# The merge gates of a hybrid encoder layer by 2x2 block products, with all branch products behind them

## What was changed

The first two blocks of each gate are made as before, as four whole gate jobs. For each of the six other blocks, the two gates' blocks of the same index form a pair: a 2x2 block product (2 blocks of output channels and 2 halves of input channels; 2 halves of input channels and 2 halves of tokens) is made of seven products of 12 matmuls with 7 additions behind them, in place of two jobs of 48. The sums of the rows are made once, on DVE and POOL, and split on ACT and DVE; four sums of the weights of each pair are made on POOL. All gates are stored to a DRAM tensor and loaded again. Then all sixteen branch jobs follow in a row, with the branch rows of GLA in the place of h in `hT_parts`.

The core of the diff:

```diff
-JOBS = 2 * KD
-OUT0 = MERGE0 + 2 * JOBS
+WHOLE = [(0, 0), (0, 1), (1, 0), (1, 1)]
+PAIRS = KD - 2
+PRODUCTS = 7
+Y0 = MERGE0 + len(WHOLE)
+OUT0 = Y0 + 2 * KD
...
+SUM_COUNT = {1: 1, 4: 2, 2: 3, 6: 4}
+SUM_SLOT = {1: 0, 2: 1, 4: 2, 6: 3}
+LAST_SUM = {1: 5, 2: 1, 3: 2, 4: 3, 5: 6, 6: 7}
+W_ORDER = ((2, 3, 4, 0, 1, 5, 6), (0, 1, 2, 3, 4, 5, 6))
...
+def product_bank(p, j):
+    return (PRODUCTS * p + j + 6) % 8
...
+    g_dram = nc.dram_tensor("gates_T", (2, KD, P, S), F32, kind="Internal").ap()
...
+            def store_gate(b, i, slot):
+                sp.dma_start(g_dram[b, i], stage[:, slot, :]).then_inc(g_out[slot].sem, 16)
+            def load_pair(p):
+                if p == 0:
+                    sp.wait_ge(d_lo_ok, Y0)
+                else:
+                    sp.wait_ge(s_lo_ok.sem, s_lo_ok.at(PRODUCTS * p))
+                for n, c in enumerate((C_GA, C_GB)):
+                    slot = d_raw[:, n, :].rearrange("p (a c) -> p a c", a=KD)
+                    for i in (0, 4):
+                        sp.dma_start(slot[:, i:i + 4, :],
+                                     w_in_k[:, i:i + 4, c + (p + 2) * P:c + (p + 3) * P]).then_inc(pair_in.sem, 16)
+            def load_gate(m):
+                if m >= 2:
+                    if m - 2 < KD:
+                        sp.wait_ge(y_ev, m - 1)
+                    else:
+                        sp.wait_ge(m_ok, m - 1 - KD)
+                sp.dma_start(sg[:, m % 2, :], g_dram[m // KD, m % KD]).then_inc(sg_in[m % 2].sem, 16)
+            for n, (b, i) in enumerate(WHOLE):
+                load_job(b, 0, i, MERGE0 + n)
             sp.wait_ge(oa_out, 16 * (GH - 1))
             sp.wait_ge(o_ev, GH * NT)
-            sp.dma_start(mT[:, 0:6, :], oa_dram[0:6].rearrange("k p s -> p k s")).then_inc(oa_back, 16)
+            for k in range(KD // 2):
+                sp.dma_start(hT_again[:, k, :], h_dram[k]).then_inc(t_in[k].sem, 16)
             store_oa(GH - 1)
+            for n in range(2):
+                sp.wait_ge(g_ev, n + 1)
+                store_gate(*WHOLE[n], n)
+            load_pair(0)
+            for n in range(2, 4):
+                sp.wait_ge(g_ev, n + 1)
+                store_gate(*WHOLE[n], n - 2)
             sp.wait_ge(oa_out, 16 * GH)
-            sp.dma_start(mT[:, 6:8, :], oa_dram[6:8].rearrange("k p s -> p k s")).then_inc(oa_back, 16)
-            load_jobs(0, 4, JOBS)
+            sp.wait_ge(t_lo_ok.sem, t_lo_ok.at(2 * KD))
+            sp.dma_start(mT, oa_dram.rearrange("k p s -> p k s")).then_inc(oa_back, 16)
+            for p in range(PAIRS):
+                if p + 1 < PAIRS:
+                    load_pair(p + 1)
+                else:
+                    sp.wait_ge(s_lo_ok.sem, s_lo_ok.at(PRODUCTS * PAIRS))
+                    for m in range(2):
+                        load_job(0, 1, m, Y0 + m)
+                sp.wait_ge(s_sig.sem, s_sig.at(4 * p + 3))
+                store_gate(1, p + 2, 1)
+                sp.wait_ge(s_sig.sem, s_sig.at(4 * p + 4))
+                store_gate(0, p + 2, 0)
+            for j in range(2):
+                sp.wait_ge(g_out[j].sem, g_out[j].at(16 * KD))
+            sp.wait_ge(prod_mm.sem, prod_mm.at(PRODUCTS * PAIRS))
+            sp.wait_ge(u_ok.sem, u_ok.at(SUMS * PAIRS))
+            load_gate(0)
+            load_gate(1)
             sp.wait_ge(ob_out, 32 * MH)
-            sp.wait_ge(z_mm, 2 * GH)
-            load_stage(0, 2)
-            load_jobs(1, 0, 3)
-            load_stage(2, 4)
-            load_jobs(1, 3, 4)
-            load_stage(4, 6)
-            load_jobs(1, 4, 5)
-            load_stage(6, KD)
-            load_jobs(1, 5, JOBS)
+            load_stage(0)
+            load_stage(1)
+            for m in range(2 * KD):
+                if m + 2 < 2 * KD:
+                    load_job((m + 2) // KD, 1, (m + 2) % KD, Y0 + m + 2)
+                    load_gate(m + 2)
+                if 2 <= m + 2 < KD:
+                    load_stage(m + 2)
...
+                pool.tensor_tensor(t_whole(2, k), t_whole(2, k), t_whole(3, k), ALU.subtract).then_inc(t4_ok.sem, 1)
+            pool.wait_ge(o_tr, 4 * GH)
+            a11, a12 = d_raw[:, 0, 0:HALF], d_raw[:, 0, HALF:S]
+            a21, a22 = d_raw[:, 1, 0:HALF], d_raw[:, 1, HALF:S]
+            for p in range(PAIRS):
+                pool.wait_ge(pair_in.sem, pair_in.at(64 * (p + 1)))
+                if p:
+                    pool.wait_ge(s_lo_ok.sem, s_lo_ok.at(PRODUCTS * p))
+                pool.tensor_tensor(s_raw[:, 0, :], a21, a22, ALU.add).then_inc(s_sum.sem, 1)
+                pool.tensor_tensor(s_raw[:, 2, :], a11, a21, ALU.subtract).then_inc(s_sum.sem, 1)
+                pool.wait_ge(s_sum.sem, s_sum.at(4 * p + 1))
+                pool.tensor_tensor(s_raw[:, 1, :], s_raw[:, 0, :], a11, ALU.subtract).then_inc(s_sum.sem, 1)
+                pool.wait_ge(s_sum.sem, s_sum.at(4 * p + 3))
+                pool.tensor_tensor(s_raw[:, 3, :], a12, s_raw[:, 1, :], ALU.subtract).then_inc(s_sum.sem, 1)
...
+            def gate_products(p):
+                for j in range(PRODUCTS):
+                    pe.wait_ge(s_lo_ok.sem, s_lo_ok.at(PRODUCTS * p + W_ORDER[p > 0].index(j) + 1))
+                    if p == 0 and j in (1, 2, 4):
+                        pe.wait_ge(t_lo_ok.sem, t_lo_ok.at({1: 4, 2: 16, 4: 16}[j]))
+                    last = PRODUCTS * p + j - 8
+                    if last < 0:
+                        if j == 2 or j == 4:
+                            pe.wait_ge(g_ev, 2 + j // 2)
+                        elif j in (0, 6) or p:
+                            pe.wait_ge(oa_dve, 2 * GH)
+                            pe.wait_ge(oa_act, 2 * GH)
+                    elif last % PRODUCTS == 0:
+                        pe.wait_ge(p1_ok.sem, p1_ok.at(last // PRODUCTS + 1))
+                    else:
+                        pe.wait_ge(u_ok.sem, u_ok.at(SUMS * (last // PRODUCTS) + LAST_SUM[last % PRODUCTS]))
+                    hi, lo = w_slot(j)
+                    for k in range(KD // 2):
+                        cols = slice(k * P, (k + 1) * P)
+                        h_hi, h_lo = h_operand(j, k)
+                        mm = three(ps[:, product_bank(p, j), :], hi[:, cols], lo[:, cols], h_hi, h_lo,
+                                   k == 0, k == KD // 2 - 1)
+                    mm.then_inc(prod_mm.sem, 1)
+            def branch_job(m):
+                n, k, bank = Y0 + m, m % 2, 2 * m % 8
+                pe.wait_ge(d_lo_ok, n + 1)
+                if m == 0:
+                    pe.wait_ge(p1_ok.sem, p1_ok.at(PAIRS))
+                    pe.wait_ge(u_ok.sem, u_ok.at(SUMS * (PAIRS - 1)))
+                elif m < 4:
+                    pe.wait_ge(u_ok.sem, u_ok.at(SUMS * (PAIRS - 1) + (0, 5, 3, 7)[m]))
+                else:
+                    pe.wait_ge(y_ev, m - 3)
+                o_hi, o_lo = (oT_hi, oT_lo) if m >= KD else (hT_hi, hT_lo)
+                for rows in (range(0, 4), range(4, KD)):
+                    for half in range(2):
+                        toks = slice(half * HALF, (half + 1) * HALF)
+                        for c in rows:
+                            cols = slice(c * P, (c + 1) * P)
+                            if m % KD == 0 and half == 0:
+                                pe.wait_ge(oT_lo_ok, m + c + 1)
+                            mm = three(ps[:, bank + half, :], d_hi[:, k, cols], d_lo[:, k, cols],
+                                       o_hi[:, c, toks], o_lo[:, c, toks], c == 0, c == KD - 1)
+                mm.then_inc(d_used, 1)
...
+            gate_job(2)
+            gate_job(3)
+            for p in range(PAIRS):
+                gate_products(p)
+            for m in range(2 * KD):
+                branch_job(m)
+            pe.wait_ge(y_ev, 2 * KD - 2)
...
+            def sums_T(k):
+                rows = g_mix_neg[:, k:k + 1]
+                dve.wait_ge(t_in[k].sem, t_in[k].at(16))
+                dve.tensor_tensor(t_whole(0, k), hT_again[:, k, HALF:S], hT_again[:, k, 0:HALF],
+                                  ALU.subtract).then_inc(t_sum.sem, 1)
+                dve.wait_ge(t_sc.sem, t_sc.at(k + 1))
+                dve.wait_ge(t_sum.sem, t_sum.at(3 * k + 2))
+                dve.scalar_tensor_tensor(out=t_whole(1, k), in0=hT_again[:, k, HALF:S], scalar=rows,
+                                         in1=hT_again[:, KD // 2 + k, HALF:S], op0=ALU.mult,
+                                         op1=ALU.add).then_inc(t_sum.sem, 1)
+                dve.wait_ge(t_sum.sem, t_sum.at(3 * k + 3))
+                dve.scalar_tensor_tensor(out=t_whole(3, k), in0=t_whole(0, k), scalar=rows,
+                                         in1=hT_again[:, KD // 2 + k, HALF:S], op0=ALU.mult,
+                                         op1=ALU.add).then_inc(t_sum.sem, 1)
...
+            def weights_low(p, order):
+                for j in order:
+                    dve.wait_ge(s_hi_ok.sem, s_hi_ok.at(PRODUCTS * p + W_ORDER[p > 0].index(j) + 1))
+                    hi, lo = w_slot(j)
```

(249 more changed lines are left out.)

42 lines of the change are left out of this document (32 added, 10 removed).

## The computation

```python
# S = 1024 tokens, D = 1024
h = rmsnorm(x, g_mix)
proj = h @ w_in                  # its last 2 * 1024 columns are the gates
...                              # y_a: gated linear attention (GLA) @ w_gla_out
...                              # y_b: latent attention (MLA) @ w_mla_out
g = sigmoid(gates)
merged = g[..., :D] * y_a + g[..., D:] * y_b
x = x + merged @ w_o
...                              # then an expert-choice feed-forward layer of 16 experts
```

## Where the time went without the edit

| what | value |
| --- | --- |
| time, median of 3 runs | 1990.21 us |
| the profiled execution: span | 1988.0 us |
| its mean granted clock | 0.988 |
| PE busy | 1912.0 us (96%) |
| DVE busy | 1266.5 us (64%) |
| ACT busy | 999.0 us (50%) |
| POOL busy | 134.6 us (7%) |
| share of PE in the chain that ended last | 88% |
| from 960 to 1280 us, in the merge: PE busy in every window read | 100% |
| in the same windows: DVE and ACT busy | 15 to 49%, 12 to 32% |

### Its profile

The page is one execution under the profiler, slowest core; times in us unless marked ns, Lnnn a source line. Parts: engine busy times, 40 slices in busy tenths (PEclk is TensorE's granted clock), DMA queues, the critical chain, the costliest instruction groups (busy, mean ns, idle before and its releaser), DMA issues.

```text
span 1988.0 us, 26338 instructions
## 1 busy us (share of the span) xinstructions
PE 1912.0 (96%) x9396; PEld 1611.6 (81%) x9396; DVE 1266.5 (64%) x1672; ACT 999.0 (50%) x1620; POOL 134.6 (7%) x135
## 2 busy tenths in 40 slices
PE   7999999999999999999999999996599999999997
PEld 7988888888878888888888888885488888888886
DVE  4476776776865655655212223434889899898986
ACT  6565555555552434343211212222277787877775
POOL 1021111011000000000000000000010110101010
PEclk9999999999999999999999999998799999999999
DMA  6100000000321202023212311334799999999992
GB/s 204 43 23 12 22 23 17 23 17 12 117 65 33 65 22 75 11 75 111 69 53 64 117 52 44 133 143 178 282 354 399 401 392 401 392 400 391 401 392 73
DMA packets 139731, 303.12 MB, mean 152 GB/s; under 512 B 16256, under 2 KB 70912, under 8 KB 139648
## 3 DMA queue, kind: packets, MB, share of 16 engines
q1 hardware_dynamic: 135040, 285.20, 38.5%
q0 software_dynamic: 4608, 16.78, 3.3%
HBM read 272.58 MB, written 29.36 MB: 152 GB/s over the span
## 4 chain that ended last, share of the span: by engine, by line
PE 88%; DVE 7%; ACT 2%; issue 1%; DMA 1%; POOL 1%; SPq 0%; ACTq 0%; DVEq 0%; POOLq 0%
PE ps L832 23%; PE ps L834 23%; PE ps L833 23%; PE ps L821 7%; PE ps L909 5%; PE ps L1118 1%; PE ps L1130 1%; PE ps L949 1%; PE ps L948 1%; DVE pT_lo L1340 1%; PE ps L1224 1%; PE ps L1102 1%; PE ps L1128 1%; DVE top_i L1912 1%; DVE qR L1521 1%
## 5 line engine op out<-in xcount | busy, mean ns | idle before, releaser
L1340 DVE TENSOR_TENSOR w_lo<-w_raw,w_hi 128x1024 fp32r<-128x1024 f32 x384 | 442.7, 1221 | 53.9 <-ACT w_hi L2367 53.7
L2367 ACT ACTIVATE w_hi<-w_raw 128x1024 fp32r<-128x1024 f32 x384 | 370.8, 1053 | 5.1 <-DMA w_raw<-in_w_gate_e 4.8
L1340 DVE TENSOR_TENSOR d_lo<-d_raw,d_hi 128x1024 fp32r<-128x1024 f32 x58 | 71.0, 1224 | 297.1 <-ACT d_hi L2147 296.9
L832 PE MATMUL ps<-w_hi,xeT_hi 128*128 128x512 f32 x512 | 201.2, 393 | 1.9 <-DVE xeT_lo L1340 1.0
L834 PE MATMUL ps<-w_hi,xeT_lo 128*128 128x512 f32 x512 | 199.6, 390 | 0.0
L833 PE MATMUL ps<-w_lo,xeT_hi 128*128 128x512 f32 x512 | 199.6, 390 | 0.0
L2147 ACT ACTIVATE d_hi<-d_raw 128x1024 fp32r<-128x1024 f32 x58 | 61.5, 1061 | 273.7 <-PE ps L834 273.6
L832 PE MATMUL ps<-hT_parts,d_hi 128*128 128x512 f32 x384 | 151.0, 393 | 0.8 <-DVE obS L1593 0.8
L834 PE MATMUL ps<-hT_parts,d_lo 128*128 128x512 f32 x384 | 149.7, 390 | 0.0
L833 PE MATMUL ps<-hT_parts,d_hi 128*128 128x512 f32 x384 | 149.7, 390 | 0.0
L1570 DVE TENSOR_REDUCE row_max<-ps 128x1 f32<-128x1024 f32 x64 | 78.3, 1224 | 104.5 <-PE ps L949 104.5
(11 more groups left out here) (328 smaller groups left out, 4085.7 us busy)
## 6 DMA issues: line engine op xcount, KB each, us to landing
w_raw<-in_w_gate_e SPq DMA_DIRECT2D x128, 512.0 KB, 7.3
w_raw<-in_w_up_e SPq DMA_DIRECT2D x128, 512.0 KB, 7.3
w_raw<-in_w_down_e SPq DMA_DIRECT2D x128, 512.0 KB, 6.0
d_raw<-in_w_in SPq DMA_DIRECT2D x80, 256.0 KB, 3.0
xs<-in_x SPq DMA_DIRECT2D x8, 512.0 KB, 12.1
rows_T<-hT SPq DMA_DIRECT2D x2, 2048.0 KB, 7.0
mla_out_T<-obS SPq DMA_DIRECT2D x16, 256.0 KB, 2.1
carry<-rows_T SPq DMA_DIRECT2D x1, 4096.0 KB, 14.7
```

The source lines that it names most:

```text
L832: pe.matmul(out_ap, a_hi, b_hi, start=start, stop=False)
L1340: return dve.tensor_tensor(dst, whole, high.bitcast(F32), ALU.subtract)
L2367: nc.scalar.activation(w_hi[:, n % RING, :], w_raw[:, n % RAW, :], ACT.Copy).then_inc(hi_ok, 1)
```

## Expected

PE was taken to bound the merge; its 16.3 us saving was nearly lost to a 20.5 us serial loop, with pairs ending at 1087 us against 1089 before. Sum: 2 us less, 1988 us, range 1976 to 1999.

## Timing with the edit

The kernel now needs 0.89% more time.

The changed kernel takes 2007.37 us (median of 4 runs, 2007.29 to 2008.46) against 1989.99 us before: a ratio of 1.0089, with a 95% interval of 1.0078 to 1.0101. It is slower by 17.4 us; the range ended at 1999.

A forecast was written before the change was run, and what follows sets the result against it.

The forecast's parts named there:

- PE bounds the kernel before, and the products save 16.3 us of PE work: Merge: PE busy throughout; six pairs of gate jobs shrink from 96 to 84 matmuls, 16.3 us less, the whole possible gain.
- The added work is serial, and its loop, not PE, sets the pace: Gate pairs: 14.5 us landing to landing off PE plus 6 us store and load, 20.5 us against PE's 19.0.
- POOL's term: In the pairs' loop: three POOL sums of 1.0 us each, half of the 2.03 us of a 1024-wide one.
- Pair 1's weights stand behind 4 MB of branch rows and land near 982 us: Merge start: the branch rows' load goes ahead of pair 1's weights, which land some 4 us too late.
- About 1 us of stall at the start: Merge start: sums and splits of the rows fit under gate jobs 1 to 3, with about 1 us of stall.
- The third product of the last pair: End of pairs: last pair waits for late sums of the pair ahead; 9.5 us in the sum ending at 1087 us.
- The branch jobs cost PE nothing new: After the pairs: sixteen branch jobs in a row should cost PE nothing new, nor should the output projection.
- The strongest way to the other side: Loop takes 22.5 us, by contention of store with load or POOL with DVE: 8 us more, 1996 us; slower overall 0.32.

## Afterwards

### Why the prediction was wrong

The kernel became slower by 17.4 us (1989.99 to 2007.37, ratio 1.0089). The main cause is a serial loop: the load of a pair's weights lands, POOL forms the sums, ACT and DVE split them in turn with the additions of the pair ahead, ACT makes the last gate block, SP stores it, and only then SP issues the next load. The landings are 22.75 us apart, where PE needs 19.0 for seven products and needed 21.7 for the two jobs that they replace. With a second raw buffer, which takes the load out of the loop, the kernel took 1986.97 us: 20.4 us less, of which about 3 us belong to an earlier first landing.

- **PE bounds the kernel before, and the products save 16.3 us of PE work.** Right as a size. With the waits in and behind the pairs all but removed (second buffer, and pair 1's weights ahead of the branch rows) the kernel took 1983.22 us, 6.4 below the kernel before, and 16.3 less the 6.5 us of waits left and 3.4 us of slow clock behind them is 6.4.
- **The added work is serial, and its loop, not PE, sets the pace.** Right, and the root of the result. The size was the largest miss: 20.5 us predicted, 22.75 measured, 9 us over four turns. From landing to the next issue it was 15.9 us for an estimated 14.5, from issue to landing 6.9 for about 6. POOL's term failed most: three sums at 1.0 us were taken as half of a 1024-wide operation that ran alone, and they took 1.3, 1.7 and 1.7. The splits on DVE beside them took 1.2 to 1.6 us instead of 0.7. With POOL's sums cut to 16 columns (three of them then took 0.6 us) the part from landing to issue was 12.4 us, the loop 19.2 and the kernel 1989.89 us. So POOL with its effect on DVE took about 4.1 us of a turn where 3.0 were counted: 1.1 us of the 2.25, beside 0.9 of the transfers. The Trainium skill ("SBUF — State Buffer", "Who interferes with whom") says that DVE and POOL share a pair of ports, and that a DVE operation with two inputs in SBUF contends with one of POOL that reads SBUF. The trace agrees, and also with its other side: additions with one input in PSUM stayed at 0.68 us beside POOL.
- **Pair 1's weights stand behind 4 MB of branch rows and land near 982 us.** Right in mechanism; they landed at 985.9. With the two loads swapped they landed 8.6 us earlier, and the kernel took 1999.78 us: this order costs 7.6 us, of which the prediction counted 4.
- **About 1 us of stall at the start.** Wrong: PE waits 4.8 us ahead of the first product and 0.9 ahead of a gate job. Pair 0's weights landed at 955.8 us, POOL's first sum of them took 3.35 us beside DVE's splits of the row sums, and ACT and DVE could split the third sum only from 961.6 us on. Issuing this load 6 us earlier, with the other two changes in place, gained nothing (1983.41 against 1983.22 us), as the row of splits on DVE was the limit then. The branch rows, and pair 1's weights behind them, were sent only at 969.3 us, when the last rows had been split; how much of the 3.9 us by which pair 1's weights landed late comes from this is not shown.
- **The third product of the last pair, whose bank waits for additions of the pair ahead, starts 9.5 us behind the landing of its weights.** It was 11.2 us, with the same sums and splits on the way as in the loop. The pairs end near 1102 us instead of 1087: 3.9 of landing, 9.0 of loop and 1.7 here.
- **The branch jobs cost PE nothing new.** Wrong by 6 us at their very start: the split of the third branch row stands on DVE behind five additions of the last pair, PE waits 2.7 us for it, and then runs at half clock for 6.8 us, which costs 3.4. All later branch jobs run without a wait. The late first landing, the loop, the last pair and this stall add up to 20.7 us beyond the forecast; in the profile the last branch matmul starts 18.5 us later than before, where about 2 us earlier were forecast.
- **The granted clock** was left out of the prediction. In the merge it stood at half for 23.9 us. Taken as half of that it would be 12 us, but within the pairs PE only waits less where it works slower: with extra matmuls that kept the clock full in pairs 1 to 5 the kernel took 2009.44 us, no less. So of the four low stretches the one at the branch jobs is a cost of its own; the one at the first product only shortened the wait for pair 1's late weights that came next, of which 1.4 us were left.
- **The strongest way to the other side** was a loop of 22.5 us, by contention of the store with the load or of POOL with DVE, at 1996 us. Such a loop came, with 22.75. The other 11 us of the time are mostly the late first landing, the later sums of the last pair and the stall at the branch jobs, which that way left as they were.

The step that failed is thus the size of the loop (20.5 us for 22.75), by POOL's sums, their effect on DVE and the transfers, and beside it two stalls taken as 1 us and as nothing: 5.7 us of waits at the start, a part of which is hidden by the late landing, and 6.1 us at the branch jobs. The gain on PE was real and is more than lost in waits.

### What to carry to other kernels

When arithmetic is taken off the engine that bounds a stage, write down the loop of loads, helper operations and stores that feeds it, from one landing to the next, and compare it with the engine's new pace, not the old: here 22.75 us against 19.0. A load issued in program order behind a store of the pair ahead puts every helper into that loop; a second buffer takes it out again. A late first landing shifts the whole loop: 8.6 us of it were worth 7.6 here. Slow clock inside the loop cost nothing as long as the loop was the limit. Once the loop was gone (second buffer, and pair 1's weights first), the 6.5 us of waits ahead of and behind the pairs and the 3.4 us of slow clock counted in full.

### What the runs showed of the hardware

- POOL's addition or subtraction of two 128x512 float32 operands took 1.26 to 1.29 us with DVE idle. Beside DVE it took 1.29 or 1.74 us within the pairs, and 3.35 us beside a row of DVE's splits. DVE's subtraction of two SBUF operands of that size took 0.68 us alone and 1.20 to 1.55 beside POOL. An addition with one operand in PSUM took 0.68 us beside POOL too.
- In the merges of the seven kernels with the pairs, the waits of PE of 4.8 to 5.5 us were each followed by half clock, of 3.4 us in five and 6.8 in two. Waits of 2.7 to 3.6 us were followed by 3.4 or 6.8 us of it in most cases and by none in three: 3.3 us in the kernel with the change, 2.7 with the second buffer, and one of two of 3.1 with pair 1's weights first. Waits of 1.4 us or less were followed by none.
- Four loads of 256 KB, the first issued 1.2 us behind the issue of one of 4 MB, took 12.1 us to land, against 4.3 where only stores of 1 MB stood ahead. With these loads issued first, the last of them landed 6.8 us behind the issue of the first instead of 15.5.
